# One head at a time for probabilities times values, and added products of ones around the opening block and the last expert rows

## The diff under test

The ones tile is set in two pieces. Behind the four products of ones come four more, of 256, 128, 128 and 128 columns, each waiting for a memset on GpSimd, and a last one of 256 columns that waits for the first input piece. Each product of a pair of heads with the values becomes two, with 64 value columns and 64 query columns each, written to the lower or upper half of the partitions; one copy on ScalarE then does where there were two. Behind the products of the expert steps 58 to 61 come three products of ones with 256 columns each, written to a part of a bank that nobody reads.

```diff
@@ -81,7 +81,8 @@
 
 PSUM_RING = 6
 
-WARM = 4
+WARM, PACED = 4, (UC, P, P, P)
+KEPT = 4
 
 
 class Banks:
@@ -194,6 +195,7 @@
 
     c = room(16)
     BIAS, keys_t = at("bias", [P, HP, SEQ], c), at("keys_t", [P, 2 * PH, NKEYS], c)
+    paced = at("paced", [P, 3 * P], c + 6 * KB)
     S = at("att_scores", [P, HP, SEQ], c + 8 * KB)
     mask = at("valid", [P, SEQ], c + 8 * KB)
     GLR = at("glr_t", [P, SEQ], c + 10 * KB)
@@ -267,7 +269,7 @@
         [f"g{k}" for k in range(4)]
     folds = ["gq_t", "aq0_t", "aq1_t"] + [f"wo{k}_t" for k in range(4)] + \
         [("q_t", 0, half) for half in range(2)] + [f"g{k}_t" for k in range(4)]
-    ps = Banks(nc, bank, parts + ["og0", "og1", "gla_o"])
+    ps = Banks(nc, bank, parts + ["og0", "og1", "gla_o", "pv0", "pv1"])
     early = ["gk0", "gk1", "ak0", "ak1", "ak2", "ak3", "rb", ("av", 0, 0), "glr", "gq", ("av", 0, 1), "z0", "z1", "aq0", "gq_t",
              ("av", 0, 2), "aq1", "aq0_t", "aq1_t", ("av", 0, 3), ("av", 1, 0), ("av", 1, 1), ("av", 1, 2), "gla_s0", "gla_s1"] + \
         [("score", h) for h in range(HP)] + [("av", 1, 3), "gla_o", "og0", "og1", ("ax", 0), None] + \
@@ -291,6 +293,7 @@
     s_xi_moved, s_hmade = sem("x_own_moved"), sem("h_made")
     s_raw = {place: sem(f"raw_loaded_{place}") for place in RAWS}
     s_hi, s_lo = sem("weights_high"), sem("weights_low")
+    s_tick = sem("warm_tick")
     s_const, s_dconst, s_biased, s_iota = sem("pool_consts"), sem("dve_consts"), sem("bias_masked"), sem("iota_made")
     s_ssq, s_rms, s_rstd, s_rd = sem("ssq_made"), sem("rms_made"), sem("rstd_made"), sem("rstd_diag_made")
     s_xh, s_xl, s_wr, s_xg, s_xo = sem("xg_t_high_made"), sem("xg_t_low_made"), sem("rank_weights_split"), \
@@ -441,6 +444,11 @@
             nc.gpsimd.iota(iota[:], [[1, NCAND]], base=0, channel_multiplier=0,
                            allow_small_or_imprecise_dtypes=True).then_inc(s_iota, 1)
 
+            for tick in range(len(PACED)):
+                if tick:
+                    pool.wait_ge(s_tick, tick)
+                nc.gpsimd.memset(paced[:], 0.0).then_inc(s_tick, 1)
+
             pool.wait_ge(s_gain, 1)
             for d in range(ND):
                 pool.wait_ge(s_first[d], 16)
@@ -528,6 +536,11 @@
             pe.wait_ge(s_dconst, 1)
             for _ in range(WARM):
                 mm(bank[-1][:, 0:UC], ones[:, 0:P], ones[:, 0:UC], start=True, stop=True)
+            for tick, n in enumerate(PACED):
+                pe.wait_ge(s_tick, tick + 1)
+                mm(bank[-1][:, 0:n], ones[:, 0:P], ones[:, 0:n], start=True, stop=True)
+            pe.wait_ge(s_first[0], 16)
+            mm(bank[-1][:, 0:UC], ones[:, 0:P], ones[:, 0:UC], start=True, stop=True)
 
             cols = [(name, u, slice(half * P, (half + 1) * P)) for u, names in enumerate((("gk0", "gk1"), ("ak2", "ak3"), ("ak0", "ak1")))
                     for half, name in enumerate(names)]
@@ -544,6 +557,7 @@
                         if d == ND - 1 and made is s_xl:
                             last.then_inc(*ps.made(name))
 
+            pe.wait_ge(s_dconst, 3)
             pe.wait_ge(s_rd, NT)
             pe.wait_ge(*ps.is_free("rb"))
             for t in range(NT):
@@ -653,10 +667,12 @@
                         pe.wait_ge(*ps.was_read(("av", h // 2, t)))
                 pe.wait_ge(*ps.was_read(("p_t", h)))
                 for t in range(NT):
-                    last = mm(ps.at(f"pv{h // 2}")[:, h % 2 * P:(h % 2 + 1) * P], VA[:, t, h * P:(h + 1) * P], PT[:, h, tok[t]],
-                              start=(t == 0), stop=(t == NT - 1))
-                if h % 2:
-                    last.then_inc(*ps.made(f"pv{h // 2}"))
+                    for par in range(2):
+                        mine, a_head = slice(par * ATT_DH, (par + 1) * ATT_DH), h * P + par * ATT_DH
+                        last = mm(ps.at(f"pv{h // 2}")[mine, h % 2 * CHUNK:(h % 2 + 1) * CHUNK], VA[:, t, a_head:a_head + ATT_DH],
+                                  PT[:, h, t * P + par * CHUNK:t * P + (par + 1) * CHUNK], start=(t == 0), stop=(t == NT - 1))
+                        if h % 2 and t == NT - 1:
+                            last.then_inc(*ps.made(f"pv{h // 2}"))
             pe.wait_ge(*ps.was_read("gla_o"))
             pe.wait_ge(*ps.is_free("gla_t"))
             for m in range(NP):
@@ -780,6 +796,10 @@
                         if half or j == PAIRS - 1:
                             last.then_inc(s_val, 1)
 
+                    if PAIRS - PARTED - KEPT <= j < PAIRS - PARTED:
+                        for _ in range(3):
+                            mm(ps.at("final")[:, UC:SEQ], ones[:, 0:P], ones[:, 0:UC], start=True, stop=True)
+
                     if r + 1 < ROUNDS:
                         if r and i < 4:
                             query(r + 1, i // 2, i % 2)
@@ -863,7 +883,7 @@
                     act.wait_ge(s_xl, 1)
                     act.wait_ge(s_xo, 1)
                 A(squares[:], XR[t][:], ACT.Square, accum_out=ssq[:, t:t + 1]).then_inc(s_ssq, 1)
-            act.wait_ge(s_dconst, 2)
+            act.wait_ge(s_dconst, 3)
             act.wait_ge(s_ssq, NT)
             A(rms[:, 0:NT], ssq[:, 0:NT], ACT.Sqrt, scale=1.0 / D, bias=eps[:]).then_inc(s_rms, NT)
             act.wait_ge(s_rank, 16)
@@ -934,11 +954,8 @@
 
             def attended(k):
                 act.wait_ge(*ps.is_full(f"pv{k}"))
-                for par in range(2):
-                    mine = slice(par * ATT_DH, (par + 1) * ATT_DH)
-                    last = A(MT[mine, GLA_HEADS + 2 * k:GLA_HEADS + 2 * k + 2, :], ps.at(f"pv{k}")[mine, 0:UC]
-                             .rearrange("p (h t) -> p h t", h=2)[:, :, par * CHUNK:(par + 1) * CHUNK], ACT.Copy)
-                last.then_inc(*ps.read(f"pv{k}"))
+                A(MT[:, GLA_HEADS + 2 * k:GLA_HEADS + 2 * k + 2, :], ps.at(f"pv{k}")[:, 0:P].rearrange("p (h t) -> p h t", h=2),
+                  ACT.Copy).then_inc(*ps.read(f"pv{k}"))
 
             attended(0)
             attended(1)
@@ -1031,8 +1048,9 @@
                 V_.reciprocal(rstd[:, k:k + 1], rms[:, k:k + 1]).then_inc(s_rstd, 1)
                 dve.wait_ge(s_rstd, k + 1)
 
-            V_.memset(ones[:], 1.0).then_inc(s_dconst, 1)
+            V_.memset(ones[:, 0:UC], 1.0).then_inc(s_dconst, 1)
             V_.memset(eps[:], EPS).then_inc(s_dconst, 1)
+            V_.memset(ones[:, UC:], 1.0).then_inc(s_dconst, 1)
 
             dve.wait_ge(s_first[0], 16)
             V_.tensor_copy(FH[:, :, 0, :], first_weights(0)).then_inc(s_hi00, 1)
```

## What the kernel has to compute

```python
def one_chunk(c):                      # 64 query tokens; 8 heads of 64 values
    ...
    sc = jnp.einsum('bhqd,bhkd->bhqk', qc, kc).astype(f32) * scale + bias
    sc = jnp.where(valid, sc, -1e30)
    pr = jax.nn.softmax(sc, axis=-1).astype(vc.dtype)
    return jnp.einsum('bhqk,bhkd->bhqd', pr, vc)
...
act = jnp.einsum('thkd,td->thk', u_tab[e], xb).astype(jnp.float32)
hid = (gate * jax.nn.gelu(act, approximate=False)).astype(xb.dtype)
return jnp.einsum('thk,thkd->td', hid, v_tab[e])
```

## Baseline

| | before |
|---|---|
| median of 3 executions | 358.17 us (357.79 to 360.34) |
| profiled execution, its own time | 356.67 us |
| profiled execution, span of the slowest core (core 2) | 354.9 us |
| spans of cores 0 to 7 | 352.3, 354.2, 354.9, 350.7, 354.7, 351.9, 352.1, 353.9 us |
| TensorE busy | 296.6 us, 84% of the span |
| chain that ended last | TensorE 47%, transfers 30%, VectorE 15% |
| four records of one expert step (L778) at 143.43 us | 1.79 us |

### Profiler output for the unedited kernel

The page is one execution under the profiler, slowest core; times in us unless marked ns, Lnnn a source line. Parts: engine busy times, 40 slices in busy tenths (PEclk is TensorE's granted clock), DMA queues, the critical chain, the costliest instruction groups (busy, mean ns, idle before and its releaser), DMA issues.

```text
span 354.9 us, 4673 instructions; the slowest of 8 cores (350.7 to 354.9 us)
## 1 busy us (share of the span) xinstructions
PE 296.6 (84%) x1679; PEld 193.8 (55%) x1679; DVE 204.7 (58%) x634; ACT 88.0 (25%) x194; POOL 95.7 (27%) x114
## 2 busy tenths in 40 slices
PE   6999999999999999974678976789958776666794
PEld 4888888989779798421225621237512222222373
DVE  3572356896113285768865588855488855554515
ACT  2675127527101242100300104000004000000063
POOL 5540000800000032434333233352332442224004
PEclk9999999999999999999999998989987899999898
DMA  7999899965999949999999999999999999999400
GB/s 170 304 332 317 255 318 326 329 246 146 278 329 341 359 178 327 333 326 343 336 337 336 341 337 337 338 323 324 337 336 324 340 346 331 343 331 320 175 2 30
DMA packets 17254, 104.52 MB, mean 294 GB/s; under 512 B 2256, under 2 KB 3408, under 8 KB 5968
## 3 DMA queue, kind: packets, MB, share of 16 engines
q0 software_dynamic: 9504, 67.11, 56.1%
q1 hardware_dynamic: 7728, 37.12, 32.5%
HBM read 103.96 MB, written 0.26 MB: 294 GB/s over the span
## 4 chain that ended last, share of the span: by engine, by line
PE 47%; DMA 30%; DVE 15%; ACT 4%; issue 2%; DVEq 0%; POOLq 0%; ACTq 0%
DMA expert_row<-uv,expert 29%; PE bank L542 10%; PE bank L515 7%; PE bank L778 7%; DVE expert_row L1313 6%; PE bank L616 4%; PE bank L503 2%; DVE diag L1318 2%; PE bank L504 2%; PE bank L505 2%; PE bank L727 2%; DVE hit L1291 2%; DMA gains_x_t_first_weights<-first 2%; PE bank L628 1%; ACT gelu L983 1%
## 5 line engine op out<-in xcount | busy, mean ns | idle before, releaser
L778 PE MATMUL bank<-expert_row,diag 128*128 128x512 f32 x256 | 131.2, 646 | 49.5 <-DVE diag L1318 49.5
L778 PEld LDWEIGHTS bank<-expert_row,diag 128*128 128x128 f32 x256 | 46.8, 200 | 125.3 <-issue 124.6
L1313 DVE SCALAR_TENSOR_TENSOR expert_row<-expert_row,xf 128x1024 f32<-128x1024 f32 x64 | 78.2, 1222 | 41.2 <-DMA expert_row<-uv,expert 40.8
L475 POOL DMA_INDIRECT expert_row<-uv,expert x62 | 66.1, 1065 | 129.8 <-PE bank L778 108.9
L983 ACT ACTIVATE gelu<-acts 128x1 f32<-128x1 f32 x64 | 13.0, 203 | 166.1 <-DVE expert_row L1313 166.0
L1318 DVE TENSOR_SCALAR diag<-dup,gelu,gate 128x128 f32<-128x128 f32 x64 | 26.2, 410 | 27.2 <-ACT gelu L983 26.9
L727 PEld LDWEIGHTS bank<-h_gained_t,w_raw 128*128 128x128 f32 x192 | 22.9, 192 | 3.8 <-issue 3.8
L727 PE MATMUL bank<-h_gained_t,w_raw 128*128 128x64 f32 x192 | 22.6, 272 | 0.0
L503 PE MATMUL bank<-w_high,xg_t_high 128*128 128x256 f32 x64 | 18.4, 288 | 0.0
L504 PE MATMUL bank<-w_low,xg_t_high 128*128 128x256 f32 x64 | 18.1, 283 | 0.0
L505 PE MATMUL bank<-w_high,xg_t_low 128*128 128x256 f32 x64 | 18.1, 283 | 0.0
(11 more groups left out here) (225 smaller groups left out, 390.3 us busy)
## 6 DMA issues: line engine op xcount, KB each, us to landing
w_raw<-weights SPq DMA_DIRECT2D x25, 1024.0 KB, 15.4
x_t_first_weights<-first SPq DMA_DIRECT2D x7, 640.0 KB, 13.1
x_rows<-x SPq DMA_DIRECT2D x4, 512.0 KB, 19.6
w_ple<-w_ple SPq DMA_DIRECT2D x2, 512.0 KB, 12.0
keys_t<-keys_t SPq DMA_DIRECT2D x1, 1024.0 KB, 20.8
expert_row<-uv,expert POOLq DMA_INDIRECT x62, 13.3
gains_x_t_first_weights<-first SPq DMA_DIRECT2D x1, 656.0 KB, 5.4
bias<-bias_near SPq DMA_DIRECT2D x1, 384.0 KB, 13.5
```

Source lines behind the costliest of these rows:

```text
L475: nc.gpsimd.indirect_dma_start(row[j % RING][:], None, ins["uv"], bass.IndirectOffsetOnAxis(ap=expert[:, j:j + 1], axis=0)).then_inc(s_row ...
L778: last = mm(acc[half][:], diag[j % DIAGS][:], row[j % RING][:, D + half * SEQ:D + (half + 1) * SEQ], start=False, stop=(j == PAIRS - 1))
L1313: V_.scalar_tensor_tensor(out=u, in0=u, scalar=1.0, in1=XF[:], op0=ALU.mult, op1=ALU.mult, accum_out=acts[:, j:j + 1]).then_inc(s_dot, 1)
```

## Timing with the edit

The kernel needs nearly the same time, 0.44% less.

| | before | after |
|---|---|---|
| median of 42 executions each | 358.4 us | 357.01 us |
| ratio after to before | | 0.9956, 95% interval 0.9944 to 0.9969 |
| profiled execution, its own time | 356.67 us | 357.12 us |
| profiled execution, span of the slowest core | 354.9 us (core 2) | 355.4 us (core 1) |
| spans of all cores | 350.7 to 354.9 us | 352.4 to 355.4 us |

The kernel is faster by 0.44%, about 1.6 us; the forecast was 356.0 us in a range from 354.3 to 357.9. Each ratio and its interval are formed from fast executions alone, those in which no die ran slower at a lower clock, so a ratio isn't the quotient of the medians beside it. The two profiled executions are single draws and don't show it: the one of after is even longer than that of before. What each part did has to be read stage by stage, over all cores.

The account below looks back on a forecast made before the run. TensorE bounds the time up to the first expert row and after the last rows land, the rows' transfers between. Core 2 gains 1.7 + 0.4 = 2.1 us, core 4 1.7; taken as 2.2: 356.0 us, range 354.3 to 357.9.

Parts of the forecast that it names:

- the opening: Opening block: a slow start of the first 18 products costs 1.7 us; paced products end it and most travels through.
- the halves: Probabilities times values: 32 records in 3.57 us become 64 narrow ones, with no gain expected.
- the kept products: Last expert steps: slow rows lose 1.7 to 1.8 us; triples of about 1.3 us gain 0.4 on core 2, 1.7 on core 4.
- another line: Comparison for probabilities times values: a different source line running 64 records on column halves in 3.64 us.
- its way to the other side: Probabilities times values: halves don't overlap, 0.11 us per record, 3.5 us more; triple delays row 62, no clock gained: 361 us.

## Looking back

### Why the prediction was right about the time and wrong about two of its three parts

The kernel fell from 358.4 to 357.01 us; forecast were 356.0 us, within 354.3 to 357.9. The change has three parts, called here the opening (small products of ones that keep TensorE from a long idle time before the opening block), the halves (each product with the values split into two, one for each head) and the kept products (three products of ones, a triple, behind each of the expert steps 58 to 61). The main cause of the measured gain is time taken off TensorE ahead of the expert rows, in two places: the opening block no longer runs at half pace on some cores (about 0.8 us in the mean of four comparisons), and the products with the values are shorter (about 0.7 us), each with some 0.4 us on either side. In the whole change, taking out the opening products alone brought the time from 356.92 to 358.02 us, taking out the halves alone to 357.83 us (ratios to the kernel before 0.9974, 0.9995 and 0.9985).

**The opening: the mechanism was right, its size was not.** The prediction said that a slow start costs a core 1.7 us, that the paced products end it, and that it travels through to the end because TensorE is dense behind it. In four profiled kernels without these products 18 of 32 cores ran part of the opening's first 18 products at about half pace, in six profiled executions with them none of 48. The latest first expert product came forward from 143.77 to 141.63 us. That latest core of before isn't one that the prediction read: its first six records took 1.66 us, as at full pace, and the next six 2.73 us. The mean over cores gains less than the latest one, since a core whose input lands early now starts up to 0.9 us later. The prediction left that out; the time is set by the slowest core, so it matters little. By the Trainium skill, "TensorE: Matmul & The Clock Gate", Part 1, TensorE's array runs at 1.2 GHz when it has been idle and at 2.4 GHz when it has been busy; the durations here fit two such rates, 2.93 us for six records against 1.65, but the granted clock read 1.00 in both cases, and idle time alone doesn't tell which cores start slowly (below).

**The halves: this step failed.** The prediction said "another line runs 64 records on column halves in 3.64 us [...], so I expect nothing there". That line streams 128 columns per record, the new products only 64. Measured are 2.02 us for 64 records, 31.5 ns each, against 57 ns on that line and 112 ns in the old form. The 0.11 us for each of 64 records, which the prediction named as its way to the other side, are what a line with 64 columns but weights 128 wide takes (32 records from 139.69 to 143.26 us on core 2 before): fewer columns shortened a record only where the weights were 64 wide. The old products computed a block of 128 by 128 of which only two quarters were used; the new form computes only these, side by side. The Trainium skill, "TensorEngine Tiling (Array Packing)", section Key Properties, says that different tiles can load weights and multiply in parallel; the 2.02 us are in accord with that, but they don't single it out, as narrower weights with fewer columns could be faster one after another too, and no run separates the two. The single copy on ScalarE has no visible part: in both forms TensorE goes on behind the stage with no wait. Of the 1.56 us saved in the stage about 0.8 us arrived at the first expert product in the mean over cores (141.74 us without the halves, 140.94 and 141.00 us with them). Most of the rest went into a new gap of 0.15 to 2.10 us in the output projection, which 29 of 48 cores with the new form show and none of 32 with the old form.

**The kept products: this step failed.** The prediction gave them 0.4 us on the core that was slowest, and 1.7 us on core 4, which took 5.40 us for its last two steps where 3.6 are usual: "on core 4 it fits into the gap". Their effect on the clock at the very end was as forecast: the granted clock fell to 0.50 in the steps 61 to 63 on 10 of 40 cores without them and on none of 40 with them. On three of these 40 it fell at step 58 instead, behind 1.90 to 2.22 us of idle time ahead of the first triple. But more than half of the gaps between the late steps had been 1.0 to 1.5 us, and a triple takes 1.3 us with a step of 1.72 us behind it. So TensorE became the slower side: three triples, 3.88 us, lie in the chain of waits of core 4 after the change, and step 62 came right behind the last of them, as on 33 of the 40 cores with triples. What the clock gives back on some cores the triples take on most: no gain is left that these runs can show. The whole change took 356.92 us and the same kernel without them 356.67 us; alone they gave a ratio of 1.0011 (0.9999 to 1.0022).

**The sum.** Forecast were 2.2 us, of which 1.7 for the opening, 0.4 for the kept products on core 2, 0.1 put on top since timed executions were above the profiled one, and none for the halves. Found were about 0.8, 0 and 0.7 us. That the total came within 1.0 us of the measured one is in part luck: the missed gain of the halves stood in for what the opening and the kept products didn't bring. The opening was mis-sized at 1.7 us: that is what one slow core loses, but the time is the maximum over eight cores: before, core 4 had a fast opening and its span was all the same only 0.2 us shorter than the slowest. It was 1.8 us ahead at the first expert product and 2.65 us ahead at step 61 (328.64 us against 331.29), but then stood idle for 2.10 us until the rows of step 62 had landed and lost 1.8 us to the clock. The opening alone gave 0.9995 and the halves alone 0.9991, together 0.9959 and 0.9966. That is more than their sum, but the excess of 0.0024 isn't clear of the noise (about 0.003 by the intervals), so it isn't shown that each needs the other.

### What to carry to other kernels

When a product computes blocks that nobody reads, price the split by a line with the same number of streamed columns and the same width of weights, not by a line with only the latter. Filler products that hold the clock should be shorter than the smallest gap they go into, which no run tried here: look at the gaps of all cores, since a filler that fits behind the longest one delays the others. With eight cores and the slowest one timed, a loss that strikes a core now and then is worth much less than its size in one trace (0.8 us here, where one core lost 1.7).

### What the runs showed of the hardware that was not expected

The pace of the opening isn't visible in the granted clock. On core 2 of before the records of the opening take twice their later time while the clock column reads 1.00; at the end the same column reads 0.50. Windows of core 2 before (us, length, busy time and records of PE, PEld, DVE, ACT, POOL, clock, transfers):

```profile
8.00:10.00 2.00, 2.00 (x7) 1.54 (x6) 0.97 (x2) 0.30 (x1) 1.52 (x3) 1.00 0.97 328
...
332.00:333.00 1.00, 1.00 (x3) 0.48 (x2) 0.66 (x4) 0.20 (x1) 0.00 (x0) 0.50 0.56 229
```

Nor does the idle time in front decide it by its length. In the change with its opening products left out, core 1 started the opening after 2.20 us of idle time and took 4.22 us for 18 products, while core 6 of the same execution started after 0.79 us and took 6.29 us. And the slow stretch can begin later than the first record, as on core 7 of before.

The gap in the output projection ends at no semaphore that the profile shows, and its place in TensorE's stream is fixed: where it shows, it stands behind 48 of the 96 records of the output projection in every kernel with the opening products, and behind 58 in every kernel without them. The five opening products leave just 10 records. Timeline of core 1 with the halves alone:

```profile
106.93 3.49 PE L515 MATMUL bank<-w_raw,mixed_t 128*64 128x128 f32 x58
111.67 2.34 PE L515 MATMUL bank<-w_raw,mixed_t 128*64 128x128 f32 x38 [1.25 <-issue]
```

So the place fits a count of the instructions that TensorE has run since the start, and not an operand that one record waits for. In the old form of the products with the values the same place would lie 32 records further on, and TensorE would get there about 3.4 us later (an estimate: 1.56 us for the stage and 32 records of 57 ns), which is more than the longest gap; no core with the old form shows one.

The instruction queue's packets point the same way, less clearly. On core 0 after, a 16 KB packet of the instruction queue runs at 109 to 110 us, with the transfers at full load, and the gap ends at 111.38; on cores 1 and 4 the packet runs at 108 to 109 us and there is no gap, but cores 2, 5, 6 and 7 have their packet in that microsecond too, and gaps of 0.18 to 0.76 us. It looks like TensorE running out of loaded instructions, which it reaches sooner since the stage before got shorter and its instructions more. This is argued from the place of the gap and the packets; no run isolates it. The Trainium skill, "Runtime: NRT & Kernel Launch", section Instruction fetch mechanics, has the instructions come in 16 KB blocks by a DMA queue of the sequencer's own, mostly hidden; if this gap is such a block that came late, up to 2.10 us were not hidden here. Transfers of core 0 after, 109 to 110 us (packets, MB, share):

```profile
q1 hardware_dynamic: 38, 0.30, 92.9%
q8 instruction: 1, 0.02, 5.9%
```
